# Solved values copied by ScalarE in place of VectorE, and VectorE's work at the solve levels in another order

### What does this kernel compute?

```python
def chunk_gated_delta(q, k, v, g, beta, s0):
    ...
    lower = jnp.where(strict, jnp.einsum('bnhid,bnhjd->bnhij', kb, kc) * decay, 0.0)
    eye = jnp.eye(C, dtype=F32)
    t_inv = lax.linalg.triangular_solve(eye + lower, jnp.broadcast_to(eye, lower.shape), left_side=True, lower=True, unit_diagonal=True)
    u = t_inv @ (vc * bc[..., None])
    w = t_inv @ (kb * jnp.exp(gc)[..., None])
    ...
    def step(s, xs):
        u_i, w_i, qk_i, qd_i, kd_i, gl_i = xs
        v_new = u_i - jnp.einsum('bhcd,bhde->bhce', w_i, s)
        o_i = jnp.einsum('bhcd,bhde->bhce', qd_i, s) + jnp.einsum('bhcj,bhje->bhce', qk_i, v_new)
    ...
```

### What does the change do?

`values_and_keys` puts W and U of one direction into one bank (two banks "uwA", one for each direction: U in columns 0 to 255, half of W in 256 to 383) beside the bank "uwB" with the other half of W; its products are now in the order W, U of direction 0, then W, U of direction 1. `copy_values` of VectorE (four copies of 64x256) is gone, and ScalarE's `copy_solved` makes one copy of 128x256, two of 128x128 and four of 64x256, where it made two of 128x256. On VectorE `lower_rows` and `query_rows` move behind the subtraction and transpose of level 4, `decay_args` behind `attend_on` of level 2, `begin_turn` from ahead of `attend` to behind `attend_on` and the recurrence of level 5; ScalarE's `decay_exps` moves from level 2 to level 3, behind `attend`. In the routing both calls of `norm2` for token tile 0 move ahead of the router's second tile. Waits on the old banks name the new ones (two such places of the DMA queue's program are left out below).

```diff
--- before.py
+++ after.py
@@ -1784,33 +1784,29 @@
                 last.then_inc(banks.when_full(("p", t, lv)), 1)
 
             def values_and_keys(t):
-                keys = [("uwW", t), ("uwB", t), ("uwU", t)]
-                for key in keys:
-                    banks.new(key)
-                near, far, o = (banks.tile(key) for key in keys)
-                pe.wait_ge(*banks.free(keys[0]))
-                pe.wait_ge(*banks.free(keys[1]))
+                far = banks.new(("uwB", t))
+                pe.wait_ge(*banks.free(("uwB", t)))
                 pe.wait_ge(*banks.read_out(("p", t, LAST)))
                 for d in range(2):
+                    o = banks.new(("uwA", t, d))
+                    pe.wait_ge(*banks.free(("uwA", t, d)))
                     pe.wait_ge(vk_ready, G(t, d) + 1)
                     for h in range(H):
                         for b in range(2):
-                            n0 = 128 * d + HD * (h // 2)
-                            last = mm((near if b == h % 2 else far)[hpart(h), n0:n0 + HD], vk[d][HALVES[b], 1, h, :], invT[t % 2][HALVES[b], d, h, :],
-                                      start=True, stop=True)
-                            if (d, h) == (1, H - 1):
-                                last.then_inc(banks.when_full(keys[0] if b == h % 2 else keys[1]), 1)
-                pe.wait_ge(*banks.free(keys[2]))
-                for d in range(2):
+                            n0 = HD * (h // 2)
+                            to = o[hpart(h), 256 + n0:256 + n0 + HD] if b == h % 2 else far[hpart(h), 128 * d + n0:128 * d + n0 + HD]
+                            last_w = mm(to, vk[d][HALVES[b], 1, h, :], invT[t % 2][HALVES[b], d, h, :], start=True, stop=True)
+                    if d == 1:
+                        last_w.then_inc(banks.when_full(("uwB", t)), 1)
                     for h in range(H):
                         for b in HALVES:
-                            last = mm(o[b, 256 * d + HD * h:256 * d + HD * h + HD], invT[t % 2][b, d, h, :], vk[d][b, 0, h, :], start=True, stop=True)
-                last.then_inc(banks.when_full(keys[2]), 1)
+                            last = mm(o[b, HD * h:HD * h + HD], invT[t % 2][b, d, h, :], vk[d][b, 0, h, :], start=True, stop=True)
+                    last.then_inc(banks.when_full(("uwA", t, d)), 1)
 
             def state_products(s):
                 for d in range(2):
                     t = CHUNK_AT[s][d][0]
-                    pe.wait_ge(*banks.read_out(("uwW", t)))
+                    pe.wait_ge(*banks.read_out(("uwA", t, d)))
                     pe.wait_ge(*banks.read_out(("uwB", t)))
                 for par in range(2):
                     banks.new(("ws", s, par))
@@ -1831,7 +1827,7 @@
             def value_products(s):
                 if s == 0:
                     for d in range(2):
-                        pe.wait_ge(*banks.read_out(("uwU", CHUNK_AT[0][d][0])))
+                        pe.wait_ge(*banks.read_out(("uwA", CHUNK_AT[0][d][0], d)))
                 else:
                     pe.wait_ge(vnew_ready, s)
                 new = vnew if s else u_of(0)
@@ -2282,8 +2280,18 @@
                     copy_out(("kk", t, par), kk_sb[:, par::2, :], lambda o: o[:, 0:P].rearrange("p (c n) -> p c n", c=2))
 
             def copy_solved(t):
-                for x, key in enumerate((("uwW", t), ("uwB", t))):
-                    copy_out(key, w_of(t)[:, :, x], lambda o: o[:, 0:256].rearrange("p (d g n) -> p d g n", d=2, g=2))
+                copy_out(("uwB", t), w_of(t)[:, :, 1], lambda o: o[:, 0:256].rearrange("p (d g n) -> p d g n", d=2, g=2))
+                for d in range(2):
+                    key = ("uwA", t, d)
+                    act.wait_ge(*banks.full(key))
+                    o = banks.tile(key)
+                    act.activation(w_of(t)[:, d, 0], o[:, 256:384].rearrange("p (g n) -> p g n", g=2), ACT.Copy).then_inc(act_step, 1)
+                    act.wait_ge(act_step, act_steps())
+                    for b in range(2):
+                        u = u_of(STEP_OF[(d, t, b)])[HALVES[b]]
+                        act.activation(u, o[HALVES[b], 0:256].rearrange("p (h n) -> p h n", h=H), ACT.Copy).then_inc(act_step, 1)
+                        act.wait_ge(act_step, act_steps())
+                    act.sem_inc(banks.when_read(key), 1)
 
             for name in CHUNKS:
                 if name == "dn_gate":
@@ -2445,9 +2453,9 @@
             for t in range(4):
                 for lv in range(1, LAST + 1):
                     copy_out(("y", t, lv), turned[t % 2], lambda o: o.rearrange("p (d h n) -> p d h n", d=2, h=H))
-                    if t < 3 and lv == 2:
+                    attend(n)
+                    if t < 3 and lv == 3:
                         decay_exps(t + 1)
-                    attend(n)
                     if t < 3 and lv == 1:
                         copy_keys(t + 1)
                     if (t, lv) == (3, 1):
@@ -2954,18 +2962,9 @@
                 dve.wait_ge(inverse_begun, t + 1)
                 turn_blocks(invT[t % 2], inv[t % 2])
 
-            def copy_values(t):
-                dve.wait_ge(*banks.full(("uwU", t)))
-                for d in range(2):
-                    for b in range(2):
-                        src = banks.tile(("uwU", t))[HALVES[b], 256 * d:256 * d + 256].rearrange("p (h n) -> p h n", h=H)
-                        V.tensor_copy(u_of(STEP_OF[(d, t, b)])[HALVES[b]], src).then_inc(dve_step, 1)
-                        dve.wait_ge(dve_step, dve_steps())
-                dve.sem_inc(banks.when_read(("uwU", t)), 1)
-
             def new_values(s):
                 for d in range(2):
-                    dve.wait_ge(*banks.read_out(("uwU", CHUNK_AT[s][d][0])))
+                    dve.wait_ge(*banks.read_out(("uwA", CHUNK_AT[s][d][0], d)))
                 two = lambda o, at: o[:, at:at + P].rearrange("p (g n) -> p g n", g=2)
                 for par in range(2):
                     dve.wait_ge(*banks.full(("ws", s, par)))
@@ -3084,27 +3083,26 @@
                         df_sums()
                     if (t, lv) == (3, 5):
                         df_norm()
-                    if t < 3 and lv == 2:
-                        decay_args(t + 1)
-                    if t < 3 and lv == 4:
-                        lower_rows(t + 1)
-                        if t + 1 >= 2:
-                            query_rows(t + 1)
-                    if t < 3 and lv == LAST:
-                        begin_turn(t + 1)
                     attend(n)
                     dve.wait_ge(*banks.full(("p", t, lv)))
                     V.tensor_tensor(invT[t % 2], invT[t % 2], blocks_of(banks.tile(("p", t, lv))), ALU.subtract).then_inc(banks.when_read(("p", t, lv)), 1)
                     dve.wait_ge(*banks.read_out(("p", t, lv)))
                     if lv < LAST:
                         turn_blocks(inv[t % 2], invT[t % 2])
+                    if t < 3 and lv == 4:
+                        lower_rows(t + 1)
+                        if t + 1 >= 2:
+                            query_rows(t + 1)
                     attend_on(n)
                     n += 1
+                    if t < 3 and lv == 2:
+                        decay_args(t + 1)
                     for kind, step in RECUR.get((t, lv), ()):
                         (new_values if kind == "ws" else new_state)(step)
+                    if t < 3 and lv == LAST:
+                        begin_turn(t + 1)
                     if (t, lv) == (3, 3):
                         scale_gates()
-                copy_values(t)
             def norm_heads(i):
                 dve.wait_ge(head_rstd_ready, 4 - i)
                 dn4 = mix[:, i, 256:512].rearrange("p (h n) -> p h n", h=H)
@@ -3178,6 +3176,8 @@
                     for g in range(2):
                         before_norm(0, g)
                     shares_of(0)
+                    for g in range(2):
+                        norm2(0, g)
                 dve.wait_ge(*banks.full(("rt", t)))
                 dve.wait_ge(rstd_ready, 3 + t)
                 V.scalar_tensor_tensor(rt[:, t, :], banks.tile(("rt", t))[:, 0:E1], rstat[:, 2 + t:3 + t], rt_bias[:, 0:E1],
@@ -3186,9 +3186,7 @@
                 V.tensor_reduce(rstat[:, 4 + t:5 + t], rt[:, t, :], AX.X, ALU.max, negate=True).then_inc(dve_step, 1)
                 dve.wait_ge(dve_step, dve_steps())
                 dve.sem_inc(rt_max, 1)
-            norm2(0, 0)
             shares_of(1)
-            norm2(0, 1)
             dve.wait_ge(*banks.full("affT"))
             o = banks.tile("affT")[0:E1, 0:S]
             for r in range(CAP1 // 8):
@@ -3675,7 +3673,7 @@
                 k4 = kv_tm[:, t, 0:GW].rearrange("p (h n) -> p h n", h=H)
                 v4 = kv_tm[:, t, GW:2 * GW].rearrange("p (h n) -> p h n", h=H)
                 if t:
-                    pool.wait_ge(*banks.full(("uwU", t - 1)))
+                    pool.wait_ge(*banks.full(("uwA", t - 1, d)))
                 else:
```

(6 more changed lines are left out.)

### Where does the old version spend its time?

How to read it: one execution, slowest core, us unless ns; L and a number is a source line. 1 busy time by engine, 2 the same in 40 slices (tenths; PEclk the granted TensorE clock), 3 DMA queues, 4 the chain that set the end, 5 groups by cost and what they waited for, 6 DMA issues and landing times.

```text
span 2046.8 us, 26229 instructions
## 1 busy us (share of the span) xinstructions
PE 1641.6 (80%) x10520; PEld 824.2 (40%) x10520; DVE 605.3 (30%) x1186; ACT 280.9 (14%) x581; POOL 122.3 (6%) x135
## 2 busy tenths in 40 slices
PE   7999997756666666666555667999999999999997
PEld 3677775111111111111111114888888433333332
DVE  3887765000000000000000003674603422222222
ACT  3214422000000000000000002214311100000001
POOL 0026412000000000000000001100100000000000
PEclk9999998888878777777888778999999999999999
DMA  9872056999999999999999997577257999999997
GB/s 394 358 262 87 3 217 254 420 432 432 430 433 431 427 436 430 430 430 432 431 431 430 434 433 295 194 307 272 94 208 301 423 426 428 426 428 427 428 427 294
DMA packets 55058, 730.42 MB, mean 357 GB/s; under 512 B 6145, under 2 KB 6593, under 8 KB 11330
## 3 DMA queue, kind: packets, MB, share of 16 engines
q1 hardware_dynamic: 52848, 722.23, 84.3%
q10 hardware_dynamic: 2130, 7.07, 1.0%
HBM read 728.19 MB, written 1.09 MB: 356 GB/s over the span
## 4 chain that ended last, share of the span: by engine, by line
PE 47%; DMA 41%; DVE 7%; issue 2%; ACT 1%; POOL 1%; DVEq 0%; SPq 0%; ACTq 0%; POOLq 0%
DMA ring<-in_w_moe 41%; PE psum L944 9%; PE psum L1150 7%; PE psum L985 5%; PE psum L619 4%; PE psum L965 2%; PE psum L637 2%; PE psum L1523 2%; PE psum L1300 2%; PE psum L1312 1%; PE psum L1326 1%; PE psum L1881 1%; PE psum L919 1%; DVE ring L2737 1%; PE psum L1578 1%
## 5 line engine op out<-in xcount | busy, mean ns | idle before, releaser
L619 PE MATMUL psum<-ring,main 128*32 128x512 f32 x2016 | 324.9, 803 | 193.2 <-DMA ring<-in_w_moe 187.7
L619 PEld LDWEIGHTS psum<-ring,main 128*32 128x32 f32 x2016 | 74.8, 141 | 433.0 <-DMA ring<-in_w_moe 234.7
L637 PE MATMUL psum<-ring,main 128*32 128x512 f32 x1000 | 149.3, 746 | 76.3 <-DMA ring<-in_w_moe 76.3
L679 DVE TENSOR_TENSOR main<-main,psum 128x512 f32<-128x512 f32 x16 | 11.0, 687 | 561.7 <-ACT main L700 561.7
L1150 PE MATMUL psum<-main,ring 128*128 128x256 f32 x768 | 167.6, 379 | 0.0
L944 PE MATMUL psum<-ring,main 128*64 128x512 f32 x688 | 153.8, 594 | 4.6 <-DMA ring<-in_w_moe 4.6
L1150 PEld LDWEIGHTS psum<-main,ring 128*128 128x128 f32 x768 | 145.4, 190 | 19.9 <-issue 0.5
L637 PEld LDWEIGHTS psum<-ring,main 128*32 128x32 f32 x1000 | 33.8, 128 | 175.4 <-DMA ring<-in_w_moe 104.0
L944 PEld LDWEIGHTS psum<-ring,main 128*64 128x64 f32 x688 | 48.7, 137 | 104.6 <-issue 92.2
L682 DVE TENSOR_TENSOR main<-psum,main 128x512 f32<-128x512 f32 x16 | 11.1, 692 | 242.8 <-PE psum L637 242.8
L700 ACT ACTIVATE main<-psum 128x512 f32<-128x512 f32 x16 | 9.6, 597 | 511.5 <-PE psum L619 511.5
(11 more groups left out here) (499 smaller groups left out, 1938.1 us busy)
## 6 DMA issues: line engine op xcount, KB each, us to landing
ring<-in_w_moe SPq DMA_DIRECT2D x70, 4096.0 KB, 23.7
ring<-in_w_moe SPq DMA_DIRECT2D x105, 2048.0 KB, 23.0
main<-in_w_moe SPq DMA_DIRECT2D x20, 2048.0 KB, 29.3
ring<-in_w_in SPq DMA_DIRECT2D x34, 1024.0 KB, 6.4
main<-in_w_moe SPq DMA_DIRECT2D x33, 1024.0 KB, 17.8
ring<-in_w_mod_t SPq DMA_DIRECT2D x24, 1024.0 KB, 6.0
main<-in_w_mod_t SPq DMA_DIRECT2D x16, 1024.0 KB, 8.3
ring<-in_w_moe SPq DMA_DIRECT2D x13, 1024.0 KB, 10.2
```

Source lines behind the costliest of these rows:

```text
L619: last = mm(psum[32 * j:32 * j + 32, b, :], xg1[:, k, :], w[:, 512 * j:512 * j + 512], start=k == 0, stop=k == KT - 1)
L637: last = mm(psum[q:q + 32, BANK_Y, :], hidT[:, P * (f % 4) + 32 * (f // 4):P * (f % 4) + 32 * (f // 4) + 32], w[:, r, 512 * g:512 * g + 51 ...
```

### What were the times without the change?

| what | value |
|---|---|
| median of 3 runs | 2048.73 us (2048.59 to 2050.01) |
| the profiled execution | 2048.59 us, span 2046.8 us, mean granted clock 0.907 |
| TensorE busy | 1641.6 us (80% of the span) |
| VectorE / ScalarE / GpSimd busy | 605.3 / 280.9 / 122.3 us |
| chain that ended last | PE 47%, DMA 41%, DVE 7%, issue 2%, ACT 1%, POOL 1% |
| 177 to 198 us (first tile) | PE 19.57, DVE 14.77, ACT 10.60 busy of 21; DMA share 0.01 |
| 198 to 226 us (second tile) | PE 26.34, DVE 19.72, ACT 13.77 busy of 28; DMA share 0.01 |
| 226 to 264 us (third tile) | PE 33.11, DVE 30.21, ACT 18.39 busy of 38; DMA share 0.01 |
| 264 to 293 us (fourth tile) | PE 29.00, DVE 16.16, ACT 7.54 busy of 29; DMA share 0.66 |
| 362 to 700 us (experts) | DMA share 1.00, 430 GB/s |

### Faster or slower?

The kernel now needs 0.77% more time.

The changed kernel takes 2064.51 us (median of 4 runs, 2063.91 to 2066.17) against 2049.03 us (4 runs, 2048.59 to 2050.01): ratio 1.0077, 95% interval 1.0058 to 1.0094, a loss of 15.5 us.

The account below looks back on a forecast made before the run. TensorE was taken to pace the first two tiles, VectorE and ScalarE the third. Losses of 0.6 + 0.7 + 0.7 + 2.0, less about 1.8 us, gave 2 us lost: 2050.8 us, range 2046.5 to 2055.0.

Parts of the forecast that it names:

- The side of the 2 us: Whole kernel: 2 us lost, so slower, at 2050.8 us; chances faster 0.10, same 0.66, slower 0.24.
- what late preparation does to TensorE: Level 4 of tiles 1 and 2: lower_rows and query_rows hold attend_on back by 1 us each, 2.0 in the sum.
- 1.8 us of gain on VectorE: Taken off the summed losses: about 1.8 us for copies and smaller waits on VectorE.
- the stretch of half clock near 247 us: Strongest opposing case: TensorE's half clock there vanishes, copies count in full, kernel takes 2044 us; faster given 0.10.
- ScalarE's copies: Ahead of the next tile's first solve_right: five more at 0.33 us, about 1.6 us; TensorE loses 0.6 where tile 1 begins.
- The 1.79 us of VectorE's copies: Copies leaving VectorE per tile: on the path only where tile 2 begins, with the maxima following at once.
- Behind tile 3: After tile 3 VectorE's next addition waits for TensorE's product anyway, so removing the copies gains nothing there.
- begin_turn: Solve_left of tile 2 waits until about 228.5: 1.4 us lost, 0.7 given back; tile 3 loses 0.7 net.
- The routing: Second norm2, 1.68 us beside GpSimd, leaves the router wait but delays its second tile by as much: no change.

### Why was the prediction wrong?

The prediction was a loss of 2 us, to 2050.8 us with a range up to 2055.0, and a chance of 0.66 that the time would stay the same; measured were 2064.51 us and a loss of 15.5 us. The side of the 2 us was right, the size not.

**Main cause.** The new order puts the preparation of the next tile (`decay_args`, `lower_rows`, `query_rows`) on VectorE behind the step that it used to precede. Before, VectorE did it while TensorE made solve_left (the first product of a level of the inverse) and the next attention scores, and between 213 and 280 us it waited only 0.5 us for differential scores. After, TensorE stood still during the preparation (waits of 3.8, 3.2 and 1.8 us that end at its reads of PSUM), and VectorE then waited 12.2 us for the scores. With these three steps and ScalarE's exponentials between them put back, and everything else left changed, the kernel took 2055.09 us against 2050.85, and the ratio fell from 1.0077 to 1.0025: 10.7 us of the loss. What stays is what the new copies alone cost (1.0024). With the new order alone, no copy moved, it took 2062.22 us against 2050.19, ratio 1.0048.

**The step that failed: what late preparation does to TensorE.** The prediction allowed 2 us, for `lower_rows` and `query_rows` holding back `attend_on` (the second half of a piece of attention) by 1 us at two levels, had no term for the move of `decay_args`, and took off 1.8 us of gain on VectorE. Measured for the late preparation as a whole were 10.7 us. The prediction followed only the results that one engine needs of another. It left out that the preparation also reads two kinds of PSUM banks, and that eight banks go round in about one level, so that TensorE, in order, cannot run far ahead of VectorE. The bank is where the wait shows, but it was not shown to be the cause by itself: with these banks taken out of the rotation the three waits vanished and the ratio stayed 1.0077, and with TensorE kept busy as well it was 1.0057 against 1.0054 with the banks in rotation. TensorE then waited for VectorE or ScalarE at other places, and more half clock (0.80 for 0.87 from 222 to 290 us, and 0.92 for 1.00 with TensorE kept busy) may hide a small gain of the freed banks. Only the old places of the preparation brought most of the time back; by which way its late place costs it is open in part.

**Left out altogether: the half clock.** The prediction named the stretch of half clock near 247 us as something that might vanish, and never as something that might grow. Between 222 and 290 us the granted clock was 0.95 before and 0.87 after, 6.8 and 17.7 us at 1.2 GHz, each time behind a wait of TensorE: after 3.79 us of waiting, the eight records of attention's values took 1.97 us for 1.00. From tile 1 to tile 3 TensorE was busy 62.6 us for 58.6 with the same 1142 records, so about 4 of the 11.15 us lost there come from the clock and 7.15 us from more idle time. With 20 idle matmuls of 128x256 in four of the waits the clock was 1.00 throughout, the experts began 4.6 us sooner and the ratio fell to 1.0054, so 4.7 us, with intervals that just overlap. This is not to be added to the 10.7 us: putting the preparation back also brings the clock back to 0.95 in its trace. The Trainium skill describes in "TensorE: Matmul & The Clock Gate", section "HAM oscillation — how this bites in real kernels", how TensorE's waits for DMA let it fall back to the low clock, so that the work behind them pays; here the waits were for other engines, and the traces agree, with the numbers above, though not behind every wait: after 1.92 us of waiting at 232.11 us solve_left took its usual 1.15 us.

**Mis-sized, and by another way: ScalarE's copies.** Predicted were five more copies, 1.6 us, and 0.6 us lost for TensorE where tile 1 begins. ScalarE went from 0.66 us to 2.6 us where tile 2 begins, at tile 1 solve_right, the second product of the level, came 1.1 us late, and the kernel with the copies alone was slower by a ratio of 1.0024 (4.7 us by the medians). Its trace loses 6.3 us from tile 1 to tile 3 with no more idle time of TensorE than before (5.7 us for 6.5): the loss there is half clock, with 0.82 of the clock from 222 to 290 us. The 1.79 us of VectorE's copies did not come back at tile 2: the maxima there waited 2.38 us for TensorE instead. Behind tile 3 VectorE's next addition still waited for TensorE, as predicted.

**Right in mechanism: begin_turn.** The prediction had solve_left of tile 2 wait for this transpose of the next tile's start and lose 1.4 us, 0.7 net. In the trace solve_left waited 1.92 us for it at tile 2 and 1.1 us at tile 3. Put back alone, it gave a ratio of 1.0068 for 1.0077, within the intervals: a small term, as predicted.

**The routing.** Predicted was no change. From the router's first products to the first expert the changed kernel took 17.0 us for 16.2 (361.5 less 344.5, 349.9 less 333.7). The two calls of `norm2`, moved ahead, took 1.65 us together instead of 0.75 and 1.68 us, and the search began 0.2 us sooner behind the router's first products, but GpSimd's last multiplication now lies beside the scan, which took 1.71 us for 0.68. The Trainium skill says in "SBUF — State Buffer", section "SBUF: two separate sides", that a VectorE instruction with two inputs in SBUF and a GpSimd instruction that reads SBUF lock each other out of a shared pair of ports. The scan has two such inputs and the multiplication reads SBUF, and the traces agree: the scan took 1.71 us beside GpSimd, here and in every other kernel with the new routing, and 0.68 us before and in the kernel with the copies alone, whose routing is the old one. The effect is below 1 us.

**Left open.** The profiled execution accounts for 11.8 of the 15.5 us; where the other runs lost 3.7 us more is not known. The part from the first expert to the end took 1696.9 us before and 1697.1 us after in the traces, but 1701.6 us with matmuls in the waits and 1702.6 us with the banks held, so differences of a few us between runs also arise behind the change. The kernel with the preparation put back ran in two groups about 7 us apart, and what parts them is not known. What each of the steps of preparation costs was not told apart: `decay_args` and `query_rows` were not put back without `lower_rows`, nor any of them without ScalarE's exponentials.

### What carries over to other kernels?

Before a step of an in-order engine is moved, list not only who needs its result but which PSUM banks it frees, and count how many banks the other engine hands out until it comes round to the same one; then ask what the engine would have waited for at the old place, for work that fills such a wait costs little there and can cost much elsewhere (here 10.7 us). A sum of waits understates a loss on TensorE where the waits also bring the half clock; compare TensorE's busy time over the same instructions, and let cheap matmuls in the waits tell how much of a loss that is. Freeing a resource that a wait names is a test of the cause, not yet a cure: here the waits went and the time stayed.

### What did the runs show of the hardware?

The place of the half clock moves with small changes of order. In the stretch from 222 to 290 us the granted clock was 0.95 before, 0.87 with the whole change, 0.82 with the copies alone, 0.80 with the banks held, and 1.00 with matmuls in four waits. So the kernel with the copies alone, with few new waits, had more half clock than the whole change. The length of a wait does not tell how much follows: ahead of the same product of the recurrence TensorE waited 1.97 us before, and the clock was 0.76 and 0.56 in the two stretches of 5 us from 245 to 255 us; with the copies alone it waited 1.65 us, and the clock was 0.51, 0.50 and 0.50 in the three from 250 to 265 us.
